# Two blocks of the first down projection made during the layer before it, and three weight tiles split earlier, in a 4-layer transformer kernel

### What does this kernel compute?

```python
x = _layernorm(DEEPNORM_ALPHA * x + gt1 * y, ln1_g[i], ln1_b[i])
x = _layernorm(DEEPNORM_ALPHA * x + gt2 * _swiglu(x * (1.0 + sc2) + sh2, w_gate, w_up, w_down), ...)
# _swiglu: (silu(h @ w_gate) * (h @ w_up)) @ w_down      hidden width 2816 = 22 blocks of 128
...
qa, ka, va, qb, kb, vb = split((h @ w_in), cuts)          # third layer, mixed attention
qa = rope(rms_norm(qa, q_norm), positions); ka = rope(rms_norm(ka, k_norm), positions)
```

### What does the change do?

1. **First down projection.** A new tensor `begun` (128 x 3072 words, at the address of `more`, a work area of the delta-rule stage) holds hi and lo of blocks 0 and 1 of `down0`'s first chunk. ACT and DVE make them at tile 20 of the gate/up stage (`ahead`); `down0` then makes only blocks 2 and 3 of that chunk itself.
2. **First and third layer norm** (ahead of the first and second gate/up stage): the `a.tile()` that opened `act_swiglu` moves ahead of `act_ln_rows(.., 1)`. DVE's `v.tile()` only moves out of `dve_swiglu` to the line before it, so DVE's order stays.
3. **Mixed attention.** On ACT kb-B's split moves ahead of the root of token tile 3 (before: behind it and behind qb's last output), on DVE ahead of the rotation of token tile 3 (before: behind it and behind the swapped k).

```diff
-        self.more = ctx.enter_context(nc.sbuf_tensor("more", [128, 3072], F32))
+        with nc.sbuf_tensor("more", [128, 3072], F32) as more:
+            self.more = more
+        self.begun = ctx.enter_context(nc.sbuf_tensor("begun", [128, 3072], F32R))
...
+def chunk_block(K, c, k, nt):
+    if nt > 4 and c == 0 and k < AHEAD:
+        return [K.begun[:, j * AHEAD * 768 + k * 768:j * AHEAD * 768 + (k + 1) * 768] for j in range(2)]
+    return [x[:, k, 0:nt * 128] for x in chunk_parts(K, c, nt)]
+
+AHEAD = 2
...
-def act_chunk(a, K, tag, c, Kn, nt, src, ready):
+def act_chunk(a, K, tag, c, Kn, nt, src, ready, first=0, end=4):
...
-    for k in range(kn):
+    for k in range(first, min(kn, end)):
         a.wait_ge(*K.at(*ready, k0 + k))
-        a.cp(chunk_parts(K, c, nt)[0][:, k, 0:nt * 128], src[:, k0 + k, 0:nt * 128]).then_inc(
+        a.cp(chunk_block(K, c, k, nt)[0], src[:, k0 + k, 0:nt * 128]).then_inc(
...
 def act_swiglu(a, K, tag, nt, T, ahead=None):
     GT = swiglu_out(K, nt)
-    a.tile()
     begun = 2
...
     for f in range(4):
-        if f % 2 == 0:
+        if f != 1:
             a.tile()
         a.root(K.tmpc[:, 60:70], ("ab", f))
         feat("ab_qb", qb5, f, 0.125)
     for f in range(4):
-        if f % 2 == 0:
+        if f == 2:
             a.tile()
         feat("ab_kb", kb5, f, 1.0)
...
     for t in range(4):
-        if t % 2 == 0:
+        if t != 1:
             v.tile()
         dve_rotate(v, K, t)
...
     v.cp(ksw[:, :, 64:128], qk[:, :, 512:576]).then_inc(*v.sig("ab_ksw"))
-    v.tile()
     v.tile()
...
     act_turn(a, K, t2, 0)
+    a.tile()
     act_ln_rows(a, K, "ln1", t2, 1)
-    act_swiglu(a, K, "g0", 6, t2)
+    act_swiglu(a, K, "g0", 6, t2, lambda: act_chunk(a, K, "down0", 0, 22, 6, swiglu_out(K, 6), ("g0_GT",), 0, AHEAD))
     a.wait_ge(*K.at("g0", *swiglu_last(6)))
-    act_out(a, K, "down0", 22, 6, swiglu_out(K, 6), ("g0_GT",))
+    act_out(a, K, "down0", 22, 6, swiglu_out(K, 6), ("g0_GT",), since=AHEAD)
```

More of the change, by code:

```diff
@@ L944, in pe_out @@
         if chunks:
-            xs = [x[:, k, t * 128:(t + 1) * 128] for x in chunk_parts(K, c, nt)]
+            xs = [x[:, t * 128:(t + 1) * 128] for x in chunk_block(K, c, k, nt)]
         else:
@@ L963, in act_chunk, with dve_chunk, act_out @@
         a.wait_ge(*K.at(tag + "_used", c - places))
-    for k in range(kn):
+    for k in range(first, min(kn, end)):
         a.wait_ge(*K.at(*ready, k0 + k))
-        a.cp(chunk_parts(K, c, nt)[0][:, k, 0:nt * 128], src[:, k0 + k, 0:nt * 128]).then_inc(
+        a.cp(chunk_block(K, c, k, nt)[0], src[:, k0 + k, 0:nt * 128]).then_inc(
             *a.sig((tag + "_chunk_hi", c, k)))
-def dve_chunk(v, K, tag, c, Kn, nt, src):
+def dve_chunk(v, K, tag, c, Kn, nt, src, first=0, end=4):
     h, k0, kn = out_chunks(Kn)[c]
-    for k in range(kn):
+    for k in range(first, min(kn, end)):
         v.wait_ge(*K.at(tag + "_chunk_hi", c, k))
-        v.lo([x[:, k, 0:nt * 128] for x in chunk_parts(K, c, nt)], src[:, k0 + k, 0:nt * 128]).then_inc(
+        v.lo(chunk_block(K, c, k, nt), src[:, k0 + k, 0:nt * 128]).then_inc(
             *v.sig((tag + "_chunk", c, k)))
-def act_out(a, K, tag, Kn, nt, src=None, ready=None, between=(), made=0, begun=0, late=False):
+def act_out(a, K, tag, Kn, nt, src=None, ready=None, between=(), made=0, begun=0, late=False, since=0):
     between, end = dict(between), len(out_chunks(Kn))
@@ L985, in act_out @@
         while src is not None and made < min(c + 2, end):
-            act_chunk(a, K, tag, made, Kn, nt, src, ready)
+            act_chunk(a, K, tag, made, Kn, nt, src, ready, 0 if made else since)
             made += 1
@@ L992, in dve_out @@
 def dve_out(v, K, tag, Kn, nt, src=None, gate=None, between=(), after=None, made=0, have=None, begun=0,
-            old=None, late=False, first=None):
+            old=None, late=False, first=None, since=0):
     between, end = dict(between), len(out_chunks(Kn))
@@ L1000, in dve_out @@
         while src is not None and made < min(c + 2, end):
-            dve_chunk(v, K, tag, made, Kn, nt, src)
+            dve_chunk(v, K, tag, made, Kn, nt, src, 0 if made else since)
             made += 1
@@ L4895, in dve_program @@
     dve_ln_second(v, K, "ln1", t2)
-    dve_swiglu(v, K, "g0", 6, t2)
+    v.tile()
+    dve_swiglu(v, K, "g0", 6, t2, lambda: dve_chunk(v, K, "down0", 0, 22, 6, swiglu_out(K, 6), 0, AHEAD))
     v.wait_ge(*K.at("gate_rows", 0, 1))
     dve_ln_cols(v, K, "m3", 1, 1, 0, 8)
-    dve_out(v, K, "down0", 22, 6, swiglu_out(K, 6), pair_of(K, CO + C_ONE), after=dve_ln_after(v, K, "ln2", t3),
+    dve_out(v, K, "down0", 22, 6, swiglu_out(K, 6), pair_of(K, CO + C_ONE), since=AHEAD, after=dve_ln_after(v, K, "ln2", t3),
             have=lambda t: ("res1", t))
```

### Where does the old version spend its time?

How to read it: one execution, slowest core, us unless ns; L and a number is a source line. 1 busy time by engine, 2 the same in 40 slices (tenths; PEclk the granted TensorE clock), 3 DMA queues, 4 the chain that set the end, 5 groups by cost and what they waited for, 6 DMA issues and landing times.

```text
span 4071.4 us, 67959 instructions
## 1 busy us (share of the span) xinstructions
PE 3839.0 (94%) x28458; PEld 3170.5 (78%) x28458; DVE 2092.8 (51%) x3098; ACT 1660.0 (41%) x2703; POOL 533.9 (13%) x607
## 2 busy tenths in 40 slices
PE   6999999889999999988999889999999998999999
PEld 4878777678888877767887765788887877778887
DVE  3667756652223445564235644545565337645664
ACT  3455554431112344443224346544334346544333
POOL 0033444303000000120200000001210013000210
PEclk8999999899999999998999899999999999999999
DMA  5244445521211221222232310312232221312232
GB/s 162 81 139 150 126 146 163 169 83 63 83 63 48 71 76 42 68 69 73 95 102 90 71 42 7 131 63 83 94 105 88 94 94 36 124 53 83 97 100 83
DMA packets 238474, 367.71 MB, mean 90 GB/s; under 512 B 9859, under 2 KB 146774, under 8 KB 237910
## 3 DMA queue, kind: packets, MB, share of 16 engines
q1 hardware_dynamic: 219248, 300.49, 22.5%
q0 software_dynamic: 18368, 62.70, 5.2%
q10 hardware_dynamic: 550, 0.17, 0.0%
HBM read 344.36 MB, written 18.96 MB: 89 GB/s over the span
## 4 chain that ended last, share of the span: by engine, by line
PE 76%; DVE 12%; ACT 8%; DMA 2%; issue 2%; ACTq 0%; DVEq 0%; POOL 0%; SPq 0%; POOLq 0%
PE psum L261 21%; PE psum L262 20%; PE psum L263 20%; PE psum L258 13%; ACT arena L391 3%; DVE arena L291 3%; DVE rw L291 2%; DVE arena L301 2%; PE psum L267 2%; ACT rw L395 2%; ACT rx L395 1%; ACT arena L395 1%; DVE rx L385 1%; DVE arena L305 1%; DMA arena<-in_ada_w 1%
## 5 line engine op out<-in xcount | busy, mean ns | idle before, releaser
L261 PE MATMUL psum<-rx,rw 128*128 128x512 f32 (+2 forms) x2864 | 1051.3, 367 | 30.3 <-DVE rw L291 18.2
L262 PE MATMUL psum<-rx,rw 128*128 128x512 f32 (+2 forms) x2864 | 1023.9, 357 | 0.0
L263 PE MATMUL psum<-rx,rw 128*128 128x512 f32 (+2 forms) x2864 | 1022.9, 357 | 0.0
L291 DVE TENSOR_TENSOR rw<-arena,rw 128x2048 fp32r<-128x2048 f32 (+3 forms) x272 | 550.5, 2024 | 821.1 <-ACT rw L395 811.2
L258 PE MATMUL psum<-arena 32*32 32x32 f32 (+8 forms) x12982 | 749.9, 245 | 81.7 <-ACT arena L395 29.4
L258 PEld LDWEIGHTS psum<-arena 32*32 32x32 f32 (+4 forms) x12982 | 574.3, 131 | 220.8 <-issue 90.2
L395 ACT ACTIVATE rw<-arena 128x2048 fp32r<-128x2048 f32 (+3 forms) x272 | 454.8, 1672 | 706.6 <-PE psum L263 689.3
L261 PE MATMUL psum<-rw,rx 128*128 128x512 f32 (+1 forms) x1816 | 701.5, 386 | 29.4 <-DVE rx L385 14.0
L262 PE MATMUL psum<-rw,rx 128*128 128x512 f32 (+1 forms) x1816 | 690.6, 380 | 0.0
L263 PE MATMUL psum<-rw,rx 128*128 128x512 f32 (+1 forms) x1816 | 690.0, 380 | 0.0
L261 PEld LDWEIGHTS psum<-rx,rw 128*128 128x128 f32 (+1 forms) x2864 | 546.2, 191 | 155.4 <-issue 29.8
(11 more groups left out here) (77 smaller groups left out, 2108.1 us busy)
## 6 DMA issues: line engine op xcount, KB each, us to landing
arena<-in_ffn_w_up SPq DMA_DIRECT2D x66, 1024.0 KB, 5.1
arena<-in_ada_w SPq DMA_DIRECT2D x48, 1024.0 KB, 6.1
arena<-in_ffn_w_down SPq DMA_DIRECT2D x40, 1024.0 KB, 5.1
arena<-in_ffn_w_gate SPq DMA_DIRECT2D x22, 1024.0 KB, 5.1
arena<-in_dn_w_in SPq DMA_DIRECT2D x16, 1024.0 KB, 5.8
arena<-in_xa_w_kv SPq DMA_DIRECT2D x16, 1024.0 KB, 5.0
arena<-in_hgrn_w_in SPq DMA_DIRECT2D x16, 1024.0 KB, 5.4
arena<-in_da_w_in SPq DMA_DIRECT2D x12, 1024.0 KB, 5.2
```

The source lines that it names most:

```text
L261: self.e.matmul(out, l[0], r[0], start=start, stop=False)
L262: self.e.matmul(out, l[0], r[1], start=False, stop=False)
L263: return self.e.matmul(out, l[1], r[0], start=False, stop=stop)
L291: return self.e.tensor_tensor(out, a, b, op)
```

### What were the times without the change?

| | us or share |
|---|---|
| median of three runs | 4068.65 |
| profiled execution | 4073.29, span 4071.4 |
| PE busy | 3839.0 (94% of the span) |
| DVE, ACT, POOL busy | 2092.8 (51%), 1660.0 (41%), 533.9 (13%) |
| chain that ended last | PE 76%, DVE 12%, ACT 8%, DMA 2%, issue 2% |
| mean granted PE clock | 0.976 |
| a weight tile, from issue to landing | 5.0 to 6.1 |
| ACT's and DVE's half of a full weight tile | 1.91 and 2.29 |

### What happened to the run time?

The edit saved 0.61% of the run time.

| | before | after |
|---|---|---|
| time, median of the runs | 4071.64 us (4 runs, 4064.72 to 4077.04) | 4049.1 us (4 runs, 4044.78 to 4051.86) |
| profiled execution: time, span | 4073.29 us, 4071.4 us | 4051.86 us, 4050.1 us |
| mean granted TensorE clock in it | 0.976 | 0.98 |

The ratio is 0.9939, with an interval of 0.9927 to 0.995: 0.61% of 4071.64, 24.8 us less. The change makes the kernel faster, by what was forecast within the measurement (0.63%, 25.7 us). The time itself was forecast at 4043 us and lies 6.1 higher: 3.0 of it are the kernel before, which had a median of 4068.65 in the three runs that the forecast started from, 0.9 the gain, and 2.3 that the two medians lie 22.5 apart where the ratio says 24.8.

A forecast was written before the change was run, and what follows sets the result against it. PE, busy 94% of the span, bounds the kernel, so only its stops and low clock pay. 2.7 + 8.5 + 6.1 + 8.4 = 25.7 us, from the median 4043 us; own range 4038 to 4048, 8-in-10 range 4034 to 4056.

The forecast's parts named there:

- The stops: PE's waits at norm 1, down0, norm 3 and kb-B: 2.55, 5.44, 5.14 and 6.44 us, nearly all to go.
- The cover: Time to spare before PE needs the data: norm 1 1.5 us, down0's block 2 2.6, kb-B 1.3, transposes 4.4.
- the stretch goes with its stop: At down0, norm 3 and kb-B slow-clock matmuls vanish with the stop ahead: 2.9, 1.7 and 1.8 us.
- the rule that speaks against its step: The Trainium skill: clock changes are not tied to the program; by it the clock's share is 3 us, time 4046.
- the 19.3 of the stops: Gain expected at the four places from the stops alone, without the clock: 19.3 us.
- the forecast's 6.4: Gain expected from the clock behind the three long stops, at down0, norm 3 and kb-B: 6.4 us.
- the 1.7 at norm 3: The up tile's 24 matmuls there take 2.7 us in place of 4.45 at the upper clock: 1.7 us gained.
- the rival in which only the stops go: All four places: clock does not come back, or a stretch elsewhere turns slow; 19.3 us gained, 4049 us; 15%.
- no new wait took the place of an old one: Rival of a new wait, tightest at norm 1 and kb-B: gain of 8 to 16 us, 4053 to 4061; 8%.
- PE, with fewer rests, is granted less clock: Rival for dense stretches, most of the program: slower once mean clock falls from 0.976 below 0.9695; 3%.
- More clock than summed came back: Rival: the slow stretch behind norm 3's turn goes too, 2 to 5 us more gain, 4039 us; 12%.
- the 0.15 added to each: At each stop, 0.15 us beyond the bracketed idle time, because a matmul's duration overlaps the next start.

The follow-up runs named there:

- two executions of after: The changed kernel profiled twice with nothing edited between: 4051.86 us, then 4049.33 us.
- the second of before: The kernel before, unedited, in a second profiled execution: 4073.44 us.
- two other kernels: The changed kernel with only down0's two blocks kept, and with only the mixed attention's part kept: 4064.26 us and 4065.98 us.
- three kernels with the same code there: The change with only both norms kept, with one block ahead, and with only ACT's half of kb-B moved: 4062.96, 4055.03 and 4064.38 us.
- the two moves that failed here: On the changed kernel, beside a third move: DVE's lo earlier at norm 3, ACT's weight-tile split earlier behind down1; all three together 4046.41 us.

### Why was the prediction right?

| place | forecast: stop + clock | measured, two executions of after against the first of before | against the second of before |
|---|---|---|---|
| norm 1 | 2.7 + 0 | 2.86, 2.86 | 2.78 |
| down0 | 5.6 + 2.9 = 8.5 | 8.49, 8.49 | 7.03 |
| norm 3 | 4.4 + 1.7 = 6.1 | 6.75, 6.75 | 5.37 |
| kb-B | 6.6 + 1.8 = 8.4 | 8.43, 8.39 | 8.26, 8.22 |
| sum | 25.7 | 26.5 | 23.4 |

- **The stops.** All four went as worked out, and each for the reason given: two operations that had room earlier. The cover was as wide as forecast at `down0` (block 2 is ready 2.7 us ahead, forecast 2.6) and at kb-B (1.38, forecast 1.4; the swapped k 4.3, forecast 4.4). At norm 1 it was 0.74 and not 1.5, since PE, without the low clock that the earlier trace rows were taken with, came 0.9 sooner. At norm 3 a stop of 0.90 is left, forecast 0.7 to 0.8.
- **The clock.** The step "the stretch goes with its stop" held at all three places in each execution of after. What did not hold is the reason given for it, that the 2.55 us stop has none behind it: the same stop has one in two other kernels, where it is 3.30 us long, and a 3.28 us stop has one or none in one and the same kernel. The prediction named the rule that speaks against its step and put the clock's share at 3 us by it; measured against the second execution of before, the four places give 23.4 us, against the first 26.5, and the ratio's 24.8 lies between. Less the 19.3 of the stops that leaves 4.1 to 7.2 for the clock at the four places, around the forecast's 6.4, so that the 25.7 came out so near is in part luck. By terms, the 1.7 at norm 3 measured 1.5 (4.45 to 2.98), as the 256-wide matmuls follow each other at 0.12 us and not at half of 0.228. So a stop's price is its length, which the program fixes, and a share of the clock, which it doesn't.
- **Rivals.** The time alone, 4049.1, is that of the rival in which only the stops go (4049), because the kernel before measured higher. The gain tells them apart: its interval is 20.4 to 29.7 us, over the rival's 19.3, and the granted clock is 1.00 at all places. What this rival has in brackets, that a stretch elsewhere turns slow in exchange, did come true in part, behind the 1.05 us stop after kb-B, for 1.4 to 1.6 us in the two executions of after. At the four places no new wait took the place of an old one. That PE, with fewer rests, is granted less clock is refuted: the mean rose from 0.976 to 0.98. More clock than summed came back at norm 3, where the stretch behind the turn is 0.66 in place of 0.54; it is worth 0.65 us (6.75 for 6.1), and three kernels with the same code there gain 6.05 to 6.08 without it. It is not the edit's alone: the unedited kernel's second execution is 1.38 shorter at this place.
- **Stop or clock.** Over the whole span the split is not the forecast's (19.3 and 6.4): idle time fell by 9.8 us and busy time by 11.5, in the second pair by 14.6 and 9.5 (spans less busy time: 4071.6 - 3837.0 and 4047.5 - 3827.5). At the four places the stops' part is: the brackets fell by 2.55 + 5.44 + 4.24 + 6.44 = 18.7 us, and with the 0.15 added to each this is the 19.3. So idle time elsewhere rose, by 8.9 us in the first pair and 3.8 in the second. Of the 8.9, 3.0 stand between 12 and 100 us, 1.3 between 1400 and 1500 and 1.8 between 2236 and 2310 (times before), in code that the change leaves alone. In part this can be the trade seen at norm 1, where faster matmuls ahead of a wait only lengthen it; that was not followed place by place.
- **The measure.** What the profiled pair alone shows, 21.4 us, has 4.5 us against it from code ahead of the first change; the ratio of the runs, 24.8, is the better measure.

### What carries over to other kernels?

Where the busiest engine stops, look at what stands ahead of the awaited operation on the other engines' queues, not at how long that operation takes; a short one that is ready early can go ahead of a long row if the row's own reader comes late enough. Work out that reader's time as well: of the two moves that failed here, one put off work that another engine was about to ask for, and one came sooner to a load and, by freeing a slot, sent a weight tile off while that load was under way. And compare two profiled executions matmul by matmul and place by place before a few us of the whole are explained, since unchanged code differs by as much.

### What was not expected of the hardware?

- One program, one stop (3.28 us of PE), and in one execution the clock stays at 1.00 behind it, while in another 8 matmuls from the seventh on run at 0.50, the 1.2 GHz level. The stop itself is the same to a hundredth.
- Up to 872 us, in code that all kernels here share, the profiled executions lie between 1.7 us under and 7.8 us over the first one of the kernel before. With that a change of 5 us can't be read from the totals of one pair. The place of the change shows it to 0.04 us between the two executions of after, and to 1.5 between the two of before, whose clock differs there.
- A low clock ahead of a wait is nearly free, since the wait takes it up: at norm 1 the stop is 2.55 behind a stretch at 0.83 and 3.30 behind one at 1.00.
- The low clock can move on to the next stop: the 1.05 us stop behind kb-B has 1.00 behind it in the kernel before and 0.51 in after, and it is so in all six executions without kb-B's own stop and in none of the five with it.
